# The scatter of an expert item's output: two float32r products per bank in place of one float32 matmul

**Trace summary.** How to read it: one execution, slowest core, us unless ns; L and a number is a source line. 1 busy time by engine, 2 the same in 40 slices (tenths; PEclk the granted TensorE clock), 3 DMA queues, 4 the chain that set the end, 5 groups by cost and what they waited for, 6 DMA issues and landing times.

```text
span 1673.2 us, 18268 instructions
## 1 busy us (share of the span) xinstructions
PE 1575.0 (94%) x7382; PEld 1145.8 (68%) x7382; DVE 962.0 (57%) x907; ACT 744.9 (45%) x709; POOL 40.4 (2%) x30
## 2 busy tenths in 40 slices
PE   5999888999998999977899999999999999999996
PEld 3887767788886887866788536885368853588633
DVE  6547657555556536566699316993059940599413
ACT  3356644334343346652477104771047720477301
POOL 0000040000000000031000000000000000000000
PEclk9998989999999988988899999999999999999998
DMA  8353254445553452246499899999999999999994
GB/s 315 128 178 112 89 186 165 176 176 186 191 181 125 145 179 101 93 163 272 187 360 374 348 426 426 426 426 395 427 425 426 426 380 426 425 426 425 394 426 191
DMA packets 66819, 473.73 MB, mean 283 GB/s; under 512 B 8000, under 2 KB 8000, under 8 KB 9904
## 3 DMA queue, kind: packets, MB, share of 16 engines
q1 hardware_dynamic: 65792, 466.90, 70.0%
q0 software_dynamic: 944, 5.68, 0.9%
HBM read 471.50 MB, written 1.05 MB: 282 GB/s over the span
## 4 chain that ended last, share of the span: by engine, by line
PE 82%; DVE 8%; DMA 5%; ACT 3%; issue 2%; POOL 1%; SPq 0%; ACTq 0%; DVEq 0%
PE ps L1510 20%; PE ps L1511 20%; PE ps L1512 20%; PE ps L1826 10%; DMA raw_a<-in_w_item 4%; PE ps L1860 3%; PE ps L1800 2%; PE ps L1789 1%; DVE lo_a L976 1%; PE ps L1833 1%; PE ps L1540 1%; PE ps L1646 1%; DMA raw_a<-in_w_mix 1%; ACT w_hi L653 1%; PE ps L1612 1%
## 5 line engine op out<-in xcount | busy, mean ns | idle before, releaser
L976 DVE TENSOR_TENSOR lo_a<-raw_a,w_hi 128x2048 fp32r<-128x2048 f32 (+2 forms) x117 | 251.3, 2153 | 193.7 <-ACT w_hi L653 192.7
L1510 PE MATMUL ps<-w_hi,act_hi 128*128 128x512 f32 (+1 forms) x704 | 283.7, 403 | 17.1 <-DVE act_lo L1042 9.9
L1511 PE MATMUL ps<-lo_a,act_hi 128*128 128x512 f32 (+1 forms) x704 | 277.7, 394 | 0.0
L1512 PE MATMUL ps<-w_hi,act_lo 128*128 128x512 f32 (+1 forms) x704 | 276.9, 393 | 0.0
L653 ACT ACTIVATE w_hi<-raw_a 128x2048 fp32r<-128x2048 f32 (+2 forms) x117 | 209.6, 1799 | 143.1 <-PE ps L1512 139.1
L1311 DVE TENSOR_TENSOR lo_a<-raw_a,w_hi 128x2048 fp32r<-128x2048 f32 x81 | 184.2, 2289 | 23.9 <-ACT w_hi L887 23.1
L1510 PE MATMUL ps<-w_hi,x_hi 128*128 128x512 f32 x448 | 179.0, 399 | 9.9 <-DVE lo_a L1311 8.0
L887 ACT ACTIVATE w_hi<-raw_a 128x2048 fp32r<-128x2048 f32 x81 | 155.3, 1918 | 66.8 <-PE ps L1512 61.5
L1311 DVE TENSOR_TENSOR lo_b<-raw_b,w_hi 128x2048 fp32r<-128x2048 f32 x72 | 164.4, 2289 | 20.9 <-ACT w_hi L887 20.7
L1512 PE MATMUL ps<-w_hi,x_lo 128*128 128x512 f32 x448 | 175.8, 392 | 0.0
L1510 PEld LDWEIGHTS ps<-w_hi,act_hi 128*128 128x128 f32 x704 | 138.3, 197 | 49.1 <-DVE act_lo L1042 6.6
(11 more groups left out here) (260 smaller groups left out, 2076.2 us busy)
## 6 DMA issues: line engine op xcount, KB each, us to landing
raw_a<-in_w_item SPq DMA_DIRECT2D x210, 1024.0 KB, 11.0
raw_b<-in_w_item SPq DMA_DIRECT2D x144, 1024.0 KB, 13.8
raw_a<-in_w_mix SPq DMA_DIRECT2D x60, 1024.0 KB, 4.8
raw_w<-in_w_item SPq DMA_DIRECT2D x24, 1024.0 KB, 13.9
raw_a<-in_w_mix SPq DMA_DIRECT2D x8, 512.0 KB, 3.7
ln_gb<-in_ln_mix POOLq DMA_DIRECT2D x2, 1024.0 KB, 4.6
cst<-in_consts SPq DMA_DIRECT2D x1, 1242.0 KB, 10.1
h<-in_x SPq DMA_DIRECT2D x1, 1024.0 KB, 5.2
```

The lines of the kernel that those rows point to most:

```text
L976: nc.vector.tensor_tensor(w_lo(slot)[:, 0:n], raw(slot)[:, 0:n], w_hi[:, HI_SLOT[g], 0:n].bitcast(F32), ALU.subtract).then_inc(s_lo, 1)
L1510: nc.tensor.matmul(dst, xh, wh, start=start, stop=False)
L1511: nc.tensor.matmul(dst, xh, wl, start=False, stop=False)
L1512: return nc.tensor.matmul(dst, xl, wh, start=False, stop=stop)
```

**Old kernel.**

- median of 3 runs: 1672.68 us (1670.4 to 1672.94)
- profiled execution: its own time / its span: 1675.04 us / 1673.2 us
- granted TensorE clock, mean: 0.962
- busy share TensorE / VectorE / ScalarE: 94% / 57% / 45%
- moved by DMA: 473.73 MB, mean 283 GB/s

**Reference program.**

```python
def moe_ffn(h, w_router, b_router, w_gate, w_up, w_down):
    """Top-2-of-8 SwiGLU experts; softmax over the two selected router logits."""
    logits = (hf @ w_router).astype(jnp.float32) + b_router.astype(jnp.float32)
    top_v, top_i = lax.top_k(logits, TOP_K)
    top_w = jax.nn.softmax(top_v, axis=-1)
    combine = jnp.sum(jax.nn.one_hot(top_i, N_EXPERTS, dtype=jnp.float32) * top_w[..., None], axis=1)
    out = jnp.zeros_like(hf)
    for e in range(N_EXPERTS):
        out = out + combine[:, e:e + 1] * swiglu(hf, w_gate[e], w_up[e], w_down[e])
```

**Modification.** An item's output is kept as two float32r tiles: `d_hi`, both halves copied by ScalarE, and `d_lo`, the difference, both halves taken by VectorE, in the place of `hid`. The scatter matrix becomes float32r. Each bank gets two accumulating products.

```diff
-        d_sb = place("d_sb", [P, D])
-        scat = place("scat", [P, TILES, P])
+        d_hi = place("d_hi", [P, D], F32R)
+
+        d_lo = at("d_lo", [P, D], F32R, hid_at)
+        scat = place("scat", [P, TILES, P], F32R)
...
-            def copy_down_left(it):
+            def copy_down_hi(it):
                 act.wait_ge(s_used, it.unit(ITEM_UNITS))
-                nc.scalar.activation(d_sb[:, 0:512], ps[:, 4, :], ACT.Copy).then_inc(s_dA, 1)
+                for half in range(2):
+                    nc.scalar.activation(d_hi[:, 512 * half:512 * half + 512], ps[:, 4 + half, :], ACT.Copy).then_inc(s_dA, 1)
...
-            def copy_down_right(it):
-                dve.wait_ge(s_used, it.unit(ITEM_UNITS))
-                nc.vector.tensor_copy(d_sb[:, 512:1024], ps[:, 5, :]).then_inc(s_dV, 1)
+            def copy_down_lo(it):
+                for half in range(2):
+                    cols = slice(512 * half, 512 * half + 512)
+                    dve.wait_ge(s_dA, it.n * 2 + (half + 1))
+                    nc.vector.tensor_tensor(d_lo[:, cols], ps[:, 4 + half, :], d_hi[:, cols].bitcast(F32), ALU.subtract).then_inc(s_dV, 1)
...
             def scatter(n):
 
-                pe.wait_ge(s_dA, n + 1)
-                pe.wait_ge(s_dV, n + 1)
                 pe.wait_ge(s_sTe, n + 1)
+
+                pe.wait_ge(s_dV, n * 2 + 2)
                 for q, bank in enumerate(SCATTER_BANKS):
                     t, half = q // 2, q % 2
-                    nc.tensor.matmul(ps[:, bank, :], scat[:, t, :], d_sb[:, 512 * half:512 * half + 512],
-                                     start=True, stop=True).then_inc(s_cb, 1)
+                    cols = slice(512 * half, 512 * half + 512)
+                    nc.tensor.matmul(ps[:, bank, :], scat[:, t, :], d_hi[:, cols], start=True, stop=False)
+                    nc.tensor.matmul(ps[:, bank, :], scat[:, t, :], d_lo[:, cols], start=False, stop=True).then_inc(s_cb, 1)
```

More of the change, by code:

```diff
@@ L289, in build @@
         sig = place("sig", [P, 1024])
+        hid_at = cursor[0]
         hid = place("hid", [P, 1024])
-        d_sb = place("d_sb", [P, D])
-        scat = place("scat", [P, TILES, P])
+        d_hi = place("d_hi", [P, D], F32R)
+        d_lo = at("d_lo", [P, D], F32R, hid_at)
+        scat = place("scat", [P, TILES, P], F32R)
         gath = place("gath", [P, TILES, P])
@@ L474, in build @@
         s_zr = sem("small_item_zeroed")
-        s_dA = sem("down_copied_left")
-        s_dV = sem("down_copied_right")
+        s_dA = sem("down_hi")
+        s_dV = sem("down_lo")
         s_sT = sem("scatter_transposed")
@@ L911, in item @@
                 if before is not None:
-                    copy_down_left(before)
+                    copy_down_hi(before)
                 splits(3, 6)
@@ L957, in _ @@
             ready_root()
-            copy_down_left(Item(STATIC_ITEMS - 1, n_loop))
+            copy_down_hi(Item(STATIC_ITEMS - 1, n_loop))
             root(1)
@@ L1344, in item @@
                 if before is not None:
-                    copy_down_right(before)
+                    copy_down_lo(before)
                 splits(3, 6)
@@ L1497, in _ @@
             last = Item(STATIC_ITEMS - 1, n_loop)
-            copy_down_right(last)
+            copy_down_lo(last)
             add_item(last.n, column(item_cw, last))
```

**Predicted.** The prediction took the stream of expert weights, with DMA and TensorE limiting by turns, as the bound. Its terms, -4.8 - 3.2 + 0.4 = -7.6 us, gave 1665 us, between 1660.5 and 1671.

**Outcome.** About level: a run takes 0.24% less time than it did.

The changed kernel takes 1668.16 us (median of 16 runs, 1664.69 to 1670.64) against 1671.97 us for the kernel before (16 runs, 1668.32 to 1674.83): a ratio of 0.9976 with a 95% interval of 0.9968 to 0.9983, so about 4.0 us less, 2.8 to 5.4. The profiled execution took 1664.69 us and spans 1662.9 us. That is the fastest of its 16, while the one of before (1675.04 us) took longer than all 16 of its own: the two traces are 10 us apart where the medians are 4 apart, so their difference must not be read as the gain.

What follows compares the result with a forecast made beforehand.

Steps and rivals of the forecast that it cites:

- TensorE's shorter scatters inside big items: In three big items TensorE sets when slots come free, so each scatter's 1.6 us counts in full: 4.8 us less.
- a longer tail: At the tail nothing covers the copies, about 2 us in a row; the four additions then bind: about 0.4 us longer.
- four items, 3.2 us: Scatters in four small items: only part of the loss stands behind each, so 0.8 us apiece, 3.2 us less.
- The split between big and small items: Of the scatter gain, 4.8 us was to come from three big items and 3.2 us from four small ones.
- The step on the added copies: The added ScalarE copy and VectorE subtraction are covered by the gate projection in seven inner scatters; only the tail lengthens, 0.4 us.
- the size of the pause: Around the passage from big to small item, transfers slowed to 330 and 379 GB/s, losing 4.8 us per pair.

**Why the forecast was near in its mechanism and twice too large.**

The forecast was 1665 us, 7.6 us less, from three steps: TensorE's shorter scatters inside big items count in full (-4.8 us), those inside small items by half (-3.2 us), and a longer tail gives 0.4 us back. Measured were 1668.16 us, about 4.0 us less, inside the stated range and half of the change forecast.

The experts run as items, in turn a big and a small one, and TensorE scatters an item's output while the next item is running. A pair of items below is one small and one big item, taken from the gather at one big item's end to that at the next one's. The clock of TensorE is called full at a granted 1.00 and fallen where it was at half at the start of a big item.

The main cause of the gain is the time that TensorE needs for a scatter. It fell from 3.4 to 3.6 us to 1.8 to 2.0 us, because a float32 matmul of 128x512 runs as two pieces that advance the chain by 0.43 us each and a float32r product advances it by 0.23. The Trainium skill ("FP8 and Floating Point Precision", TensorE Precision Notes) says that a true float32 product takes four passes through the array; the traces are near that, with 0.86 to 0.23 us, 3.7 to 1. It is the products and not the copies: with the same copies and subtractions, but one float32 matmul per bank, the kernel took 1674.31 us, where the changed kernel, run again beside it, took 1668.54. Slots of the weight ring come free sooner, and the stream of expert weights pauses less in the 32 us after each of the last three passages from a big to a small item. With the clock fallen at two big starts in both kernels it ran at 385, 364 and 383 GB/s before and at 400, 396 and 422 after (behind the fallen starts are the last two before and the first two after); with extra transposes and a full clock in both, at 388, 393 and 407 before and at 411, 416 and 418 after.

The gain ends where that stream has no more pauses. With one product instead of two, another 0.93 us less per scatter, the kernel took 1666.99 us, a ratio of 0.9974 to the kernel before where the changed kernel had 0.9971; TensorE's waits for weights rose from 1.6 to 3.9 us instead, and those for the split of one weight unit from 1.0 to 3.7. A pair of items moves 84 units, 88.1 MB, which at 426 GB/s takes 206.8 us. In the first trace of the changed kernel the stream ran at 425 and 424 GB/s through the last two of its three pairs, which took 208.0 us each; with one product it ran at 424 in both, and they took 208.0 and 207.9. The first pair took 207.1 us, but not at that floor: its stream still paused, at 357 GB/s in its first 32 us (335 before), and ran at 415 on the whole. The 426 GB/s agree with the Trainium skill ("DMA: Bandwidth & Descriptors", Measured), which has 425 GB/s for transfers of 16 MB issued from GpSimd, with the other core of its pair idle; the loads here are 1 MB each.

The step that failed is the last part of "four items, 3.2 us": the scatter in the last small item was to give 0.8 us. That item took 84.5 to 84.6 us in the three traces with float32 scatters and 85.3 to 85.5 in the three with two products, 0.9 us more. What ends it is the weight stream and no longer TensorE. With one product per scatter it took 85.3 us, and 85.5 with a float32 scatter inside it and two products in the big items, so TensorE's time there made no difference. TensorE comes to it with less of a lead in loaded weights: from its start to its end 34.6 to 35.6 MB were still moved in the float32 traces and 35.9 to 36.1 with two products. TensorE's matmuls wait 1.6 us for weights, where they used to wait for none; as the item is 0.7 us longer although its scatter is 1.6 us shorter, some 2.3 us are lost there in all. What a faster TensorE gained ahead was partly a lead given up, and there it is called in.

That step is 1.7 of the 3.6 us by which the sum was too large. The rest is not traced to a step, as two comparisons of traces at like clock come out on either side. The three pairs of items together were to take 7.2 us less (4.8 and three quarters of 3.2). They took 7.6 less with two fallen starts in both kernels (634.5 and 626.9) and 4.9 less with transposes in both (630.2 and 625.3). The last small item took 0.8 and 1.0 us more, and the tail 0.9 and 0.3 more where 0.4 was forecast. The sums, -5.9 and -3.6 us, lie around the measured -4.0.

The split between big and small items is not shown. With two products in the big items and the tail alone, the kernel took 1669.27 us, a ratio of 0.9978 (0.9965 to 0.9991), so the scatters in the big items do bring a gain of their own. Its three pairs of items took 626.9 us at a full clock, 2.6 to 3.3 us less than the two float32 traces at a full clock, where the forecast gave 4.8; against the float32 trace with two fallen starts it is 7.6 less. It is one trace, and its third pair took 209.9 us where the other two took 208.5, at the same clock.

The step on the added copies held in the traces: with the copies and subtractions alone and one float32 matmul per bank, the pairs of items took 629.5 us, no more than the 630.2 without them at the same clock, and the tail 1.2 us more. The median of that kernel, 0.16% above the kernel before (0.06 to 0.27%), leaves room for up to 3.3 us beyond the tail that no trace shows. In the tail of the changed kernel, the copies became 1.92 us in a row, and the four additions, 2.90 us, bind, as forecast, by little and in two of three traces; in the third, with the clock fallen earlier, they waited 0.2 us for TensorE.

One thing was left out of account: the size of the pause was read from one passage of one trace, 4.8 us. The big item ahead of that passage had begun at the half clock. In the two float32 traces at a full clock throughout, the last three passages ran at 386 to 413 GB/s over 32 us and not at 364 to 385, so the room for a gain was smaller than that row. How much of the gain single executions lose again when a big item starts at the half clock stays open: with the transposes in both kernels the medians were 6.5 us apart, over only 5 runs of the changed one, and the two traces 3.6 us.

**What to carry to other kernels.**

Where TensorE and a weight stream take turns as the limit, time taken out of TensorE counts only until the stream's pauses are gone: bound the gain by the bytes over the full rate (here 206.8 us a pair of items) before summing savings, and look separately at the last item, behind which no later pause can pay. Read the size of a pause from several passages, and compare only passages with the same granted clock ahead of them. When single executions scatter by as much as the gain, mark a recurring event in every trace and compare stage by stage; two profiles can be more than twice the true difference apart (here 10 us, where the medians are 4 apart).

**What the runs showed of the hardware that was not expected.**

At the start of a big item TensorE waits 1.3 to 2.4 us for the first split weights, and its clock then falls to half in some executions and not in others. It fell after four waits of 1.8 to 2.3 us and not after ten others of 1.8 to 2.4: in two of three starts of the kernel before (0.61 over 4 us, products 0.43 us apart), in none of one trace of the changed kernel, in two of three of another, and in none of the nine starts of the three kernels with one product, with float32 matmuls on the copies, and with two products in big items alone. A pair of items with such a start took 209.4 to 209.7 us in the changed kernel, against 207.1 to 208.0 without one (208.3 to 208.6 with the extra transposes). With sixteen transposes in the gap the clock was at 1.00 in six starts of six; as it was so in 14 of 18 without them, it is not shown that they kept it there.

The part of the program ahead of the experts, which no kernel here changes, also varies: the first gather of the expert part began between 804.6 and 809.7 us after the span's start in the traces.
